# Turning rows on VectorE in an expert loop, with four row buffers, another split of the feature axis and an earlier refill

## What was changed

Five things change together. (1) In the loop VectorE turns the gathered rows and the activations by its 32x32 block transpose; the two turnings of TensorE and the two copies of ScalarE are gone. (2) So that a block transpose gives what the products need, the feature axis of w1, w3, w2, the router's weights and the scale and shift vectors is split as (p k) instead of (k p): partition p holds consecutive rows, and one contiguous piece of w1 or w3 in a transfer is 8 KB instead of 2 KB, of w2 16 KB instead of 4 KB. The router's transposes read columns with a stride of 8. (3) Gathered rows, result rows and their indices have four buffers, and the loops take four tiles a turn. (4) The first half of w1 and w3 is replaced after half of the expert's last up product (`half_ps`). (5) Writes of padding rows are merged.

```diff
@@ chunks and their fetches
-            return homes[(3 * e + part) % NH].rearrange("p (k w n) -> p k w n", k=4, w=2)
+            return homes[(3 * e + part) % NH].rearrange("p (w k n) -> p k w n", k=4, w=2)
...
-                        sp.dma_start(chunk13(e, part)[:, :, w, :], src[0, ORDER[e], 512 * part:512 * (part + 1), :].rearrange(
-                            "(k p) n -> p k n", p=P)).then_inc(csem[n % NH], 16)
+                        sp.dma_start(chunk13(e, part)[:, :, w, :],
+                                     src[0, ORDER[e]].rearrange("(p k) n -> p k n", p=P)[
+                                         :, 4 * part:4 * part + 4, :]).then_inc(csem[n % NH], 16)
...
-                    sp.dma_start(chunk2(e), exp_w2[0, ORDER[e]].rearrange("(k p) n -> p k n", p=P)).then_inc(csem[n % NH], 16)
+                    sp.dma_start(chunk2(e), exp_w2[0, ORDER[e]].rearrange("(p k) n -> p k n", p=P)).then_inc(
+                        csem[n % NH], 16)
...
-                sp.wait_ge(yt_ps if part == 2 else h_ps, after)
+                sp.wait_ge((half_ps, h_ps, yt_ps)[part], after)
@@ VectorE
-            def rows_ready(n):
-
-                dve.wait_ge(t_ps, n + 1)
-                v.tensor_tensor(quads(xm), quads(X_[:, 0:QD]), wide(0), ALU.mult).then_inc(xm_ready, 1)
-                dve.wait_ge(xm_ready, n + 1)
-                v.tensor_tensor(quads(hsT), quads(xm), wide(1), ALU.add).then_inc(hs_ready, 1)
+            def take_rows(h, i):
+
+                n = 4 * h + i
+                dve.wait_ge(xg_in[i], 16 * h + 16)
+                if not isinstance(n, int) or n:
+                    dve.wait_ge(hs_ready, n)
+                v.transpose(blocks(xm), xg[i].rearrange("p (t b) -> p b t", b=KD)).then_inc(rows_taken, 1)
+                dve.wait_ge(rows_taken, n + 1)
+                v.tensor_tensor(blocks(xm), blocks(xm), wide(0), ALU.mult).then_inc(xm_scaled, 1)
+
+            def shift_rows(n):
+
+                if not isinstance(n, int) or n:
+                    dve.wait_ge(h_ps, n)
+                dve.wait_ge(xm_scaled, n + 1)
+                v.tensor_tensor(blocks(hsT), blocks(xm), wide(1), ALU.add).then_inc(hs_ready, 1)
 
             def gated(n):
+
                 dve.wait_ge(sil_ready, n + 1)
+                if not isinstance(n, int) or n:
+                    dve.wait_ge(t2_ev, n)
                 v.tensor_tensor(eact, esil, H_[:, P:2 * P], ALU.mult).then_inc(act_ready, 1)
+                if not isinstance(n, int) or n:
+                    dve.wait_ge(yt_ps, n)
+                dve.wait_ge(act_ready, n + 1)
+                v.transpose(eT.rearrange("p (b t) -> p b t", b=4), eact.rearrange("p (t b) -> p b t", b=4)).then_inc(t2_ev, 1)
...
+            with dve.Fori(1, last) as h:
+                for i in range(4):
+                    tile_step(4 * h + i + 1)
+                    scaled(h, i)
+                    take_ahead(h, i)
@@ TensorE, router and loop
-                                       xn[:, j, P * k:P * (k + 1)], ident[:])
+                                       xn[:, j, :].rearrange("p (m k) -> p m k", k=KD)[:, :, k], ident[:])
...
                 pe.wait_ge(hs_ready, n + 1)
+                if not isinstance(n, int) or n:
+                    pe.wait_ge(act_ready, n)
...
+                    if k == KD // 2 - 1:
+                        ins.then_inc(half_ps, 1)
                 ins.then_inc(h_ps, 1)
 
-            def turn_rows(n):
-                pe.wait_ge(xr_ready, n + 1)
-                for z in range(2):
-                    ins = te.transpose(X_[:, P * z:P * (z + 1)], xrow[:, P * z:P * (z + 1)], ident[:])
-                ins.then_inc(t_ps, 1)
-
-            def turn_act(n):
-                pe.wait_ge(act_ready, n + 1)
-                te.transpose(T_[:, 0:P], eact, ident[:]).then_inc(t2_ps, 1)
-
...
                 with pe.Fori(1, tiles) as t:
                     gt = base + t
                     products(gt, e, False)
-                    turn_rows(gt + 1)
                     rows_out(gt, e)
-                    turn_act(gt)
```

More of the change, by code:

```diff
@@ L127, in build @@
         row_sum = small[:, 32:34]
+        ffn_row = small[:, 36:60].rearrange("p (z k) -> p z k", z=3)
         hsum = sb("hsum", [P, 2, 2, H])
@@ L142, in build @@
         eT = pre[:, 21504:21632]
[L143 removed]
+        ysb = [pre[:, 21632:21888], pre[:, 21888:22144], hx[:, 4864:5120], hx[:, 5120:5376]]
         gfx4 = pre[:, 22144:22400]
@@ L162, in build @@
         idx_f = hx[:, 4224:4224 + MAXT]
[L163 to L166, removed]
+        cur_g = [nc.alloc_sbuf_tensor_at(f"cur_g{par}", [P, 1], I32, offset=hx_at + 4 * (5408 + 8 * par))
+                 for par in range(4)]
+        cur_s = [nc.alloc_sbuf_tensor_at(f"cur_s{par}", [P, 1], I32, offset=hx_at + 4 * (5376 + 8 * par))
+                 for par in range(4)]
         lane4 = sb("lane4", [P, 1])
@@ L181, in build @@
             xr_in y_ps x2_ready sq2 rt2 xn2_ready h2_ps h2_ev lg_ps aff_ready dch ach pch gw_z gw_in
[L182 to L185, removed]
+            rank_m oh_ready oh_used rank_ps plan_in xn_out tok_ready sil_ready t2_ev fin_out misc_in
+            rw_in h_ps hs_ready yt_ps y_ev cur_g_ready cur_s_ready acc_in gf_ps gf_ev lane_set
+            sil_warm pad_ready bank_z row_sum_ready scale_ready hc_ready h2_ev2 rows_taken xm_scaled
+            act_ready ffn_in half_ps""".split()
         (pool_step, slots_turned, vz, tr_ev2, xn_out1, rows_in, ident_s, consts_ready, cols_ps,
@@ L192, in build @@
          lg_ps, aff_ready, dch, ach, pch, gw_z, gw_in, rank_m, oh_ready, oh_used, rank_ps, plan_in,
[L193 to L197, removed]
+         xn_out, tok_ready, sil_ready, t2_ev, fin_out, misc_in, rw_in, h_ps, hs_ready, yt_ps, y_ev,
+         cur_g_ready, cur_s_ready, acc_in, gf_ps, gf_ev, lane_set, sil_warm, pad_ready, bank_z,
+         row_sum_ready, scale_ready, hc_ready, h2_ev2, rows_taken, xm_scaled, act_ready, ffn_in, half_ps) = [sem(n) for n in names]
+        xg_in = [sem(f"rows_in{par}") for par in range(4)]
+        y_in = [sem(f"sums_in{par}") for par in range(4)]
         xsem = [sem(f"x_in{j}") for j in range(NT + NC)]
@@ L331, in _ @@
             sp.wait_ge(xn_out, 8 * NT + 16)
-            sp.wait_ge(xn_out1, 8 * NT + 16)
+            sp.wait_ge(xn_out1, 8 * NT)
             sp.wait_ge(h2_ps, 2 * NT)
             fetch(8)
-            sp.wait_ge(acc_in, 16 * NT + 32)
+            sp.wait_ge(acc_in, 16 * NT + 16)
             fetch(9)
@@ L343, in _ @@
                     after = sp.value_load(plan[0:1, NE + ORDER[e + 1]:NE + ORDER[e + 1] + 1], min_val=2, max_val=MAXT)
-                sp.wait_ge(yt_ps if part == 2 else h_ps, after)
+                sp.wait_ge((half_ps, h_ps, yt_ps)[part], after)
                 fetch(n)
-            half = sp.value_load(plan[0:1, 3 * NE - 1:3 * NE], min_val=NE - 2, max_val=MAXT // 2 - 2)
-            added = sp.snap(16 * half + 32)
-            for par in range(2):
+            last = sp.value_load(plan[0:1, 3 * NE - 1:3 * NE], min_val=NE // 2 - 1, max_val=MAXT // 4 - 1)
+            added = sp.snap(16 * last + 16)
+            for par in range(4):
                 sp.wait_ge(y_in[par], added)
@@ L406, in _ @@
                         l_q[0:H, 0:TR * TC]).then_inc(tab_in, 16)
-            g.dma_start(rw[:], router_w.rearrange("(k p) e -> p k e", p=P)).then_inc(rw_in, 16)
+            for z, src in enumerate((b_mod[0, 4 * D:5 * D], b_mod[0, 3 * D:4 * D], norm_ffn[0])):
+                g.dma_start(ffn_row[:, z, :], src.rearrange("(p k) -> p k", p=P)).then_inc(ffn_in, 16)
+            g.dma_start(rw[:], router_w.rearrange("(p k) e -> p k e", p=P)).then_inc(rw_in, 16)
             g.dma_start(rb[:],
@@ L474, in _ @@
                             x2[:, j, :]).then_inc(acc_in, 16)
-            for z in range(2):
-                g.dma_start(acc_dram[TRASH + P * z:TRASH + P * (z + 1), :], x2[:, 0, 0:QD]).then_inc(acc_in, 16)
-            link(g.iota(pad_i[:], [[0, 32], [P, 2]], base=TRASH, channel_multiplier=1))
+            g.dma_start(acc_dram[TRASH:TRASH + 4 * P, :].rearrange("(p q) n -> p (q n)", q=CB), x2[:, 0, :]).then_inc(
+                acc_in, 16)
+            link(g.iota(pad_i[:], [[0, 16], [P, 4]], base=TRASH, channel_multiplier=1))
             link(g.tensor_copy(pad_row, pad_i[:]))
@@ L491, in _ @@
             pool.wait_ge(xn_out, 8 * NT + 16)
-            pool.wait_ge(xn_out1, 8 * NT + 16)
-            pool.wait_ge(acc_in, 16 * NT + 32)
+            pool.wait_ge(xn_out1, 8 * NT)
+            pool.wait_ge(acc_in, 16 * NT + 16)
             pool.wait_ge(slots_turned, 1)
[L495 to L499, removed]
+            for n in range(4):
+                gather(slot_tok[:, n:n + 1], n)
@@ L500, in _, with fetch_rows @@
             pool.wait_ge(plan_in, 1)
-            half = pool.value_load(plan[0:1, 3 * NE - 1:3 * NE], min_val=NE - 2, max_val=MAXT // 2 - 2)
-            def fetch_rows(h, par):
-                indexed = pool.snap(2 * h + par - 3)
```

(167 more changed lines are left out.)

30 lines of the change are left out of this document (11 added, 19 removed).

## The computation

```python
hx = _rms(x, norm_ffn[l]) * (1 + sc_fx) + sh_fx
x = x + g_fx * _moe(hx, router_w, router_b, exp_w1[l], exp_w3[l], exp_w2[l])

def _moe(h, router_w, router_b, w1, w3, w2):
    aff = jax.nn.sigmoid(jnp.einsum('bld,de->ble', h, router_w))
    ...                                   # best group of 4 experts, then top 2 inside it
    gates = ...                           # (tokens, 16), two entries a row are not zero
    for e in range(16):
        y = (jax.nn.silu(h @ w1[e]) * (h @ w3[e])) @ w2[e]     # w1, w3: 1024x512, w2: 512x1024
        out = out + gates[..., e:e + 1] * y
```

## Baseline

| what | before |
|---|---|
| time, median of 3 runs (lowest, highest) | 708.17 us (707.2, 708.28) |
| profiled execution: time / span | 708.76 us / 707.0 us |
| TensorE busy | 633.1 us, 90% |
| TensorE weight load busy (overlaps it) | 348.1 us, 49% |
| VectorE busy | 345.7 us, 49% |
| ScalarE busy | 229.1 us, 32% |
| GpSimd busy | 176.0 us, 25% |
| chain that ended last | TensorE 76%, VectorE 11%, issue 4%, ScalarE 4%, DMA 3% |

### One profiled run, no edit

One profiled execution on the slowest core, in us unless ns is written; L12 is line 12 of the kernel. 1 busy time (PEld: TensorE's weight loads), 2 busy tenths in 40 slices (PEclk: granted clock), 3 DMA queues, 4 the chain that ended last, 5 costly groups with the idle time before them and its releaser, 6 DMA issues.

```text
span 707.0 us, 15144 instructions
## 1 busy us (share of the span) xinstructions
PE 633.1 (90%) x5905; PEld 348.1 (49%) x5905; DVE 345.7 (49%) x823; ACT 229.1 (32%) x587; POOL 176.0 (25%) x201
## 2 busy tenths in 40 slices
PE   0799999999998999999999249999999999999991
PEld 0446544545443445555559225555555555555550
DVE  4513996587678857878755712222222222222220
ACT  4312201268886115555654001222112221222110
POOL 3033682000000010000003023344444434344431
PEclk9999999999999999999996559999999999999996
DMA  8999437633005369300059963999999999999924
GB/s 215 386 323 290 135 119 270 206 120 119 0 1 178 123 205 265 106 2 1 1 186 410 414 240 108 373 380 380 382 378 379 378 381 377 381 380 385 330 39 134
DMA packets 83507, 167.55 MB, mean 237 GB/s; under 512 B 4148, under 2 KB 26320, under 8 KB 83456
## 3 DMA queue, kind: packets, MB, share of 16 engines
q1 hardware_dynamic: 71856, 145.78, 56.9%
q0 software_dynamic: 11472, 21.00, 12.0%
q10 hardware_dynamic: 128, 0.04, 0.0%
HBM read 155.52 MB, written 12.60 MB: 238 GB/s over the span
## 4 chain that ended last, share of the span: by engine, by line
PE 76%; DVE 11%; issue 4%; ACT 4%; DMA 3%; SPq 1%; POOLq 0%; DVEq 0%; ACTq 0%
PE bank L1625 23%; PE bank L1648 12%; PE bank L1432 9%; PE bank L1542 6%; PE bank L1359 6%; PE bank L1366 4%; PE bank L1633 2%; DMA ring<-in_w_mod_dram 2%; PE bank L1519 2%; PE bank L1494 2%; PE bank L1505 2%; PE bank L1638 2%; DVE acct L886 1%; PE bank L1323 1%; DMA pre<-xn_quarters,slot_tok 1%
## 5 line engine op out<-in xcount | busy, mean ns | idle before, releaser
L1432 PE MATMUL bank<-ring,hx 128*128 128x512 f32 x256 | 113.0, 596 | 6.0 <-DVE mix L939 5.3
L487 POOL DMA_INDIRECT out_quarters<-pre,cur_s x44 | 69.6, 1581 | 146.2 <-ACT cur_s L748 123.8
L1270 DVE TENSOR_TENSOR pre<-pre,bank 128x128 f32<-128x128 f32 x44 | 12.7, 288 | 161.2 <-ACT pre L725 154.2
L1432 PEld LDWEIGHTS bank<-ring,hx 128*128 128x128 f32 x256 | 47.6, 190 | 64.1 <-issue 58.6
L1625 PE MATMUL bank<-pre 128*32 128x256 f32 x1248 | 75.1, 387 | 1.8 <-DVE pre L1266 1.4
L1625 PE MATMUL bank<-ring,pre 128*32 128x256 f32 x1152 | 68.3, 383 | 0.3 <-issue 0.2
L1542 PE MATMUL bank<-ring,mix 128*128 128x512 f32 x128 | 60.7, 594 | 0.0
L1625 PEld LDWEIGHTS bank<-pre 128*32 128x32 f32 x1248 | 41.7, 111 | 26.6 <-issue 2.7
L725 ACT ACTIVATE pre<-bank 128x128 f32<-128x128 f32 x44 | 12.2, 277 | 118.0 <-PE bank L1625 118.0
L1625 PEld LDWEIGHTS bank<-ring,pre 128*32 128x32 f32 x1152 | 38.1, 111 | 23.0 <-issue 2.4
L1359 PE MATMUL bank<-hx,ring 128*128 128x256 f32 (+1 forms) x128 | 43.7, 502 | 1.4 <-DVE hx L864 1.4
(11 more groups left out here) (282 smaller groups left out, 1033.2 us busy)
## 6 DMA issues: line engine op xcount, KB each, us to landing
pre<-in_exp_w_dram SPq DMA_DIRECT2D x28, 1024.0 KB
ring<-in_exp_w_dram SPq DMA_DIRECT2D x24, 1024.0 KB
ring<-in_w_mod_dram SPq DMA_DIRECT2D x16, 1024.0 KB, 5.2
pre<-in_exp_w_dram SPq DMA_DIRECT2D x8, 2048.0 KB
ring<-in_exp_w_dram SPq DMA_DIRECT2D x6, 2048.0 KB
ring<-in_w_in_dram SPq DMA_DIRECT2D x5, 2048.0 KB, 14.8
ring<-in_w_mod_dram SPq DMA_DIRECT2D x4, 2048.0 KB, 19.5
mix<-in_exp_w_dram SPq DMA_DIRECT2D x6, 1024.0 KB
```

The lines of the kernel that those rows point to most:

```text
L487: g.indirect_dma_start(out=acc_dram, out_offset=bass.IndirectOffsetOnAxis(ap=cur_s[par][:].bitcast(U32), axis=0), in_=ysb[par], in_offset= ...
L1432: ins = te.matmul(B[bank][:, :], hxT[:, k, P * j:P * (j + 1)], slot[:, k, :], start=(k == 0), stop=(k == KD - 1))
```

## Timing with the edit

Run time went down by 2.5%.

| | before | after |
|---|---|---|
| time, median | 707.74 us (707.2 to 708.28) | 689.95 us (688.91 to 691.91) |
| ratio, 95% interval | | 0.9752 [0.9725, 0.9778] |
| profiled execution: time / span | 708.76 / 707.0 us | 690.8 / 689.0 us |
| first product of the loop starts | 418.27 us | 422.81 us |
| last product of the loop ends | 692.38 us | 674.25 us |

What follows compares the result with a forecast made beforehand. The prediction took the weight stream, not TensorE, to bound the loop's end; savings of 18 + 1 + 5, less 1, about 23 to 24 us, gave 684 us, 8 in 10 between 677 and 693.

Steps and rivals of the forecast that it cites:

- 14 us of slack of the last weight chunk: End of the expert loop: last up chunk lands near 663 us, is used at 677, leaving only 14 us of slack.
- 1 without a named source: In the sum 18 + 1 + 5, less 1: the added 1 us of saving, given without explanation.
- That TensorE was the loop's limit, and that the turnings came off it: Expert loop: TensorE busy 39.92 of 40 us; removing both turnings frees 0.63 us a tile over 43 tiles.
- That the loop would start 2 us sooner behind the first gather, without the copy and the turn: Loop's start: copy, turn and their waits fall away before the first two tiles, worth 2 us.
- That VectorE could take the turning over unseen: Expert loop: VectorE's transposes cost about what its other passes over the same rows cost and fit behind the products.
- The slower path that was feared: Expert loop: held-up rows or slow strided transposes make tiles wait 0.8 us more than saved, near 715 us; slower 0.05.
- That the weight stream would cap the gain: Expert loop: at an unchanged transfer rate the saving stops near 18 to 20 us, TensorE waiting for the last experts' chunks.
- What a kernel bound by TensorE alone would gain, 29 us: Whole kernel: were TensorE the only limit, the change would save 29 us.
- That longer pieces would speed the stream, 5 us: Weight transfers: contiguous pieces of 8 KB instead of 2 for w1 and w3 raise the rate a little, worth 5 us.
- That an earlier refill would start the stream 4 us sooner: Weight stream in the loop: refilling behind half a product starts it some 4 us earlier.
- That what stands ahead of the loop would lose 1 us, in the router: Router, ahead of the loop: transposes with strided columns may give 1 us back.

## Looking back

### Why the kernel became 17.8 us faster, and where the prediction's sum was off

The main cause is that TensorE no longer turns rows and activations in the expert loop, which it alone had limited. A tile took 6.08 us on TensorE before and takes 5.18 us now; with three idle transposes a tile put back on TensorE, and all else of the change kept, the kernel took 711.4 us, 3.5 us more than before the change (707.9 us beside it). Without them it takes 690 us. So the rest of the change by itself costs a little, and the turnings are worth some 21 us, in a kernel whose weights come in the longer pieces.

The forecast was 684 us. It held the end of the weight stream, and not TensorE, to set the time. Its sum took 14 us of slack of the last weight chunk, 4 for an earlier start of the stream, 5 for a faster one, 1 without a named source, less 1 ahead of the loop: 23 us. Term by term the loop's end came 18.1 us earlier (692.38 to 674.25 us), and most of the difference is one term, what stands ahead of the loop.

- **That TensorE was the loop's limit, and that the turnings came off it:** right in kind, too small in size. The prediction took 0.63 us a tile, the two durations of the transposes on the chain. The saving was 0.90 us a tile: from start to start, the up products beside them fell from 3.59 to 3.45 us and the down product from 1.86 to 1.73 us. Over 43 tiles that is 38.7 us instead of 27.
- **That the loop would start 2 us sooner behind the first gather, without the copy and the turn:** half of it came. From the issue of the first gather to the loop's first product it was 9.7 us before (408.53 to 418.27) and is 9.0 now (413.83 to 422.81), of which the gather itself takes 6.5; from the first tile's products to the second's it was 7.6 and is 7.3. That is 1.0 us.
- **That VectorE could take the turning over unseen:** right. Its two transposes take 645 and 415 ns, and the larger is more than the 0.42 us of its other passes over the same rows that it was put at, but behind products of 5.18 us a tile TensorE waited for one only at the very end, 0.9 us. The slower path that was feared, strided transposes of several us each, did not come. Its sum was wrong too: a wait of 0.8 us more than is saved makes 34 us over 43 tiles and so some 742 us; the 715 us named there fit a wait of 0.8 us against the 0.63 saved.
- **That the weight stream would cap the gain:** right, and the cap is measured. The changed kernel waits 8.8 us for chunks, all of it after 600 us; its chain ends on the last expert's up chunk, landed at 662.36 us. With half of every w2 not loaded the waits vanish and the kernel takes 680.6 us, 9.3 us less. The slack was put at 14 us (landing near 663, use at 677). The chunk's products started near 679.2 us before, and by the fall of the DMA engines' share it landed near 666 us, which makes 13 us, an estimate. The landing was moved from there to 662.4 and not to near 654 as the sum of start and rate had it; behind it, the last tiles are 1.3 us shorter.
- **What a kernel bound by TensorE alone would gain, 29 us:** near the 27.3 us that the kernel with half of every w2 left out gained (707.9 to 680.6), but by luck. Its 38.7 us from the turnings were 12 more than forecast; against them stand 4.3 us of a later start of the loop, 5.8 of short waits at the start of the experts that no engine explains, and 1.7 of two waits for VectorE.
- **Where the rest of the 38.7 us went:** the loop gained 22.7 us. Of the 16.0 us between, 8.8 are waits for chunks, 1.6 are 32 products at half clock behind a wait of 4.2 us, 4.2 are waits of about 0.3 us at the start of the experts that no engine explains, and 0.9 is the last transpose: 15.5 us.
- **That longer pieces would speed the stream, 5 us:** right. With 2 KB pieces for w1 and w3 the stream ran at 377 GB/s from 520 to 560 us instead of 390 and the kernel took 697.1 us, 7 us more. The Trainium skill, "DMA: Bandwidth & Descriptors", section "Why small descriptors are slow", tells of about 3 extra cycles a packet beside one cycle per 32 bytes; applied to 2 KB and 8 KB that is an estimate of 3.4% between them. As only w1 and w3, two thirds of the weights, changed their pieces here, the estimate for the whole stream is 2.2%; the trace has 3.4% (377 to 390), the same direction and more.
- **That an earlier refill would start the stream 4 us sooner:** this term was too large, and the later start of the loop swallowed it. The first refill came 17.4 us behind the loop's first product before and comes 14.5 us behind it now, 2.9 us sooner; but the loop itself begins 4.5 us later, so the refill is issued at 437.29 us, 1.6 us later than before (435.65). With the refill put back behind the whole product it came at 438.06 us and the kernel took 691.3 us (689.2 to 693.0), not told from the changed kernel's 690.0. Near the loop's end SyncE's loads wait in a full queue, the last up chunk for 42 us, so when a home becomes free matters little there.
- **That what stands ahead of the loop would lose 1 us, in the router:** this step failed, in place and size, and it is the largest error of the sum. The router's strided transposes cost next to nothing: the first eight, at full clock, take 1.09 us instead of 1.04, the last eight, at half clock, 1.79 us before and after. It was the reduction of the scale and shift sums, priced at nothing, that grew: four times 2.01 us instead of 0.80, of which three stand on the chain (3.6 us), with falls of the granted clock behind two of them in the profiled run, one of them on the chain (1.8 us: 15.63 instead of 13.84 for the same 32 products). Another 0.8 us had been lost before the first reduction, where the clock was also lower in that run (0.50 instead of 0.68 from 36 to 40 us). At the first product of the attention the changed kernel is 6.7 us late; 1.5 us come back in the router, where the clock stayed high longer, and 0.8 behind the first gather, which leaves 4.5 us at the loop's start, a quarter of the net gain. This does not hang on one trace: in the four other kernels with this reduction the loop starts at 422.1 to 422.8 us, and each shows a fall of the clock behind two or three of the four reductions, which the kernel before does not show.
- **What made the reduction slower:** the stride in its weight loads makes one half of it; with contiguous columns it took 1.02 us. In the kernel tried for that, VectorE wrote and read back its sums in a strided order and paid 4.90 instead of 3.61 us for seven sums, so the time stayed (691.9 us). The Trainium skill, "SBUF — State Buffer", in the note on lines of 16 bytes under "Door 1: The DMA port swizzle", says that accesses that go to a new such line each time pay a penalty; the stride of 8 float32 words in the weight loads is 32 bytes, that of 64 words in VectorE's sums 256 bytes, and the trace agrees on both engines, 2.01 against 1.02 us and 4.90 against 3.61 us.

So the forecast of 684 us, for a time of 690, stood 6 us too low, and this is how its terms came out, the landing in the kernel before being an estimate: slack 13 us for 14, refill behind the loop's start 2.9 for 4, rate some 5 for 5 (what is left of the landing's move), the last tiles 1.3 for the unnamed 1, and 4.5 us lost ahead of the loop for 1. That the turnings freed 38.7 us of TensorE instead of 27 hardly shows in the time, because the weight stream set the end either way. That the slack came out at 13 us was luck in part: the chunk landed some 3 us later than read from the page, and was used 2 us later.

What stays open: whether four buffers do anything. No run took them away alone, and none the merged writes of padding rows or the longer pieces of w2 (16 KB instead of 4). The trace of before shows no wait of the row copy for a gathered row within the loop, so there was nothing for the buffers to remove there. Nor was the wait of 0.3 us at the start of the experts followed further.

### What to carry to other kernels

Price an operation that leaves a busy engine by the period of the loop, not by its own duration: three transposes of 0.63 us freed 0.90 us, because the products beside them also ran shorter. Then ask at once what limits next; here a weight stream that kept the DMA engines busy throughout took 9 us of what was freed, and making the pieces of two thirds of it four times as long gave 7 us. When a stream sets the end, whatever delays the loop's start delays the stream with it, so a cost ahead of the loop counts in full. A new layout is paid wherever the old one was read, so look for strided reads on the whole path and not only in the stage that the change is for.

### What the runs showed of the hardware

- Three 128x128 transposes in a stream of 128x32 products cost TensorE 0.90 us, 0.27 us of it in their neighbours; the same with idle transposes of the identity (6.09 us a tile).
- With a float32 stride of 32 bytes a weight load of 64 columns took 217 ns, contiguous ones of 64 columns 138 ns, and of 128 columns 192 ns. VectorE's sum, which writes and reads back its result with a stride of 256 bytes, took 0.68 us instead of 0.50.
- TensorE's granted clock fell to the lower level behind reductions of 2.0 us with one moving column each (0.66 from 145 to 150 us) and behind a wait of 4.2 us for a chunk (0.58 from 609 to 612 us); the level is 1.2 instead of 2.4 GHz, and each fall cost 1.6 to 1.8 us. Behind reductions of 0.8 us (kernel before) and 1.0 us (contiguous columns) the clock stayed at 1.00.
- With 8 KB pieces SyncE was let go of a 1 MB load after 0.4 us where the queue had room, and the loads then lay in the queue; the last w2 was issued at 631.35 us with 8 KB pieces of w1 and w3 and at 655.73 us with 2 KB pieces, while the kernels ended 7 us apart. The landing, not the issue, tells whether a chunk is early.
- The longer pieces held up another queue: the last 512 KB write of the running sums, issued by GpSimd beside the weight loads, landed 25.5 us after its issue with 8 KB pieces of w1 and w3 and 16.6 us after it with 2 KB pieces. In the changed kernel that was 0.5 us before the loop's first gather was issued, which waits for it.
